# The first chunk of each feed-forward in row tiles of at most 256 rows

## What was changed

The first chunk (`j` = 0) of each feed-forward cuts every row tile into pieces of at most 256 rows: 512 into 256 + 256, 384 into 256 + 128, 320 into 256 + 64, 264 into 256 + 8. The other 21 chunks keep their tiles.

```diff
                     w = load_w("gu%d_%d" % (layer, j))
                     a = pA.get("a", stream[0])
                     act.append(a)
-                    for lo, n in tl:
+                    for lo, n in tl if j else [(lo + i, min(256, n - i)) for lo, n in tl for i in range(0, n, 256)]:
                         ob = over(st, lo, n, bl)
                         bg, bu = bank(), bank()
                         for b, o in ((bg, 0), (bu, 1024)):
```

## The computation

```
for l in range(2):
    h = rms(x, norm_mix[l])
    x = x + mixer[l](h)          # l = 0: windowed attention + chunked gating; l = 1: HGRN2 scan
    h = rms(x, norm_ffn[l])
    x = x + (silu(h @ w_gate[l]) * (h @ w_up[l])) @ w_down[l]
```

## The kernel as it stood

| what | value |
|---|---|
| time, median of 2 runs | 1673.77 us (1672.48 to 1675.06) |
| profiled execution, its own time | 1672.46 us |
| its span on the slowest core (core 1) | 1670.9 us |
| spans of the 8 cores | 1634.1 to 1670.9 us |
| TensorE matmuls busy | 1613.6 us, 97% |
| VectorE busy | 1002.5 us, 60% |
| ScalarE busy | 621.3 us, 37% |
| GpSimd busy | 451.9 us, 27% |
| gate and up matmuls (line 1066) busy | 687.2 us, 4224 matmuls |
| down matmuls (line 1086) busy | 328.4 us, 1452 matmuls |

### One profiled run, no edit

How to read it: one execution, slowest core, us unless ns; L and a number is a source line. 1 busy time by engine, 2 the same in 40 slices (tenths; PEclk the granted TensorE clock), 3 DMA queues, 4 the chain that set the end, 5 groups by cost and what they waited for, 6 DMA issues and landing times.

```text
span 1670.9 us, 35194 instructions; the slowest of 8 cores (1634.1 to 1670.9 us)
## 1 busy us (share of the span) xinstructions
PE 1613.6 (97%) x11831; PEld 985.1 (59%) x11831; DVE 1002.5 (60%) x2124; ACT 621.3 (37%) x1161; POOL 451.9 (27%) x775
## 2 busy tenths in 40 slices
PE   6899999999999999999999999999999999999998
PEld 3454444775657666466565676665564477676443
DVE  6763544775646877456644755478777567654333
ACT  3833412654315654233321432244542265422100
POOL 5341112211222323232221412224443322122110
PEclk9888889999999999999999999999999999999999
DMA  9797698997969989979699897989779555455542
GB/s 201 153 148 107 106 157 160 169 145 120 182 124 164 194 147 206 158 177 214 174 207 201 192 209 157 203 142 211 211 155 248 162 145 136 114 162 183 180 160 73
DMA packets 77999, 278.14 MB, mean 166 GB/s; under 512 B 8848, under 2 KB 10544, under 8 KB 77792
## 3 DMA queue, kind: packets, MB, share of 16 engines
q0 software_dynamic: 56544, 204.50, 65.8%
q1 hardware_dynamic: 14848, 53.51, 9.3%
q10 hardware_dynamic: 6432, 17.88, 2.9%
HBM read 368.60 MB, written 50.36 MB: 251 GB/s over the span
## 4 chain that ended last, share of the span: by engine, by line
PE 89%; issue 3%; DVE 3%; ACT 2%; DMA 1%; POOL 1%; ACTq 0%; DVEq 0%; POOLq 0%; SPq 0%
PE bank L1066 38%; PE bank L1086 19%; PE bank L791 11%; PE bank L1126 6%; PE bank L1157 3%; PE bank L1208 3%; PE bank L940 2%; PE bank L782 1%; PE bank L1005 1%; DMA X<-sin 1%; POOL st L663 1%; PE bank L1020 1%; DMA nks<-p 1%; DVE hT L785 0%; PE bank L1273 0%
## 5 line engine op out<-in xcount | busy, mean ns | idle before, releaser
L1066 PE MATMUL bank<-hT,wt 128*128 128x264 bf16 (+3 forms) x4224 | 687.2, 319 | 3.9 <-DVE hT L785 2.3
L1066 PEld LDWEIGHTS bank<-hT,wt 128*128 128x128 bf16 x4224 | 412.0, 99 | 232.8 <-issue 48.2
L1086 PE MATMUL bank<-wt,af 128*128 128x512 bf16 x1452 | 328.4, 382 | 2.8 <-DVE af L1072 1.6
L650 POOL DMA_DIRECT2D wt<-wall x272 | 154.1, 568 | 618.9 <-PE bank L1066 194.7
L1070 ACT ACTIVATE ft<-bank 128x320 f32<-128x320 f32 (+3 forms) x264 | 122.3, 465 | 421.6 <-PE bank L1066 401.8
L1071 DVE SCALAR_TENSOR_TENSOR ft<-ft,bank 128x320 f32<-128x320 f32 (+3 forms) x264 | 137.0, 521 | 201.0 <-ACT ft L1070 200.0
L1086 PEld LDWEIGHTS bank<-wt,af 128*128 128x128 bf16 x1452 | 140.4, 98 | 168.1 <-issue 18.2
L1092 DVE SCALAR_TENSOR_TENSOR X<-bank,X 128x512 f32<-128x512 f32 (+1 forms) x140 | 93.0, 666 | 149.6 <-PE bank L1086 147.5
L1072 DVE TENSOR_TENSOR af<-ft,bank 128x320 bf16<-128x320 f32 (+3 forms) x264 | 137.4, 521 | 60.3 <-PE bank L1066 43.4
L648 POOL DMA_DIRECT2D wt<-wsc x124 | 68.5, 554 | 264.6 <-PE bank L1066 115.3
L663 POOL TENSOR_TENSOR st<-st,mhalf 128x1 f32<-128x1 f32 (+5 forms) x153 | 130.1, 851 | 20.4 <-POOL st L662 0.4
(11 more groups left out here) (212 smaller groups left out, 1683.8 us busy)
## 6 DMA issues: line engine op xcount, KB each, us to landing
wt<-wall POOLq DMA_DIRECT2D x252, 512.0 KB, 9.7
wt<-wsc POOLq DMA_DIRECT2D x112, 512.0 KB, 6.4
wsc<-wt SPq DMA_DIRECT2D x52, 512.0 KB, 9.9
X<-xin SPq DMA_DIRECT2D x18, 512.0 KB, 10.4
y<-X ACTq DMA_DIRECT2D x16, 512.0 KB, 8.3
X<-sin SPq DMA_DIRECT2D x16, 512.0 KB, 7.5
sts<-X ACTq DMA_DIRECT2D x16, 512.0 KB, 6.7
wt<-wall POOLq DMA_DIRECT2D x20, 384.0 KB, 8.5
```

The costliest lines, as they stand in the source:

```text
L650: S.op("pool", lambda e: e.dma_start(out=b.ap[:, 0:cols], in_=wall[g][:, 0:cols]), w=[b], dma=b, nbytes=512 * cols, lead=lead, prio=prio)
L1066: i = e.matmul(b.ap[:, 0:n], lhsT=w.ap[:, o + k * 128:o + k * 128 + 128], rhs=hT[st.par][:, k, lo:lo + n], start=(k == 0), stop=(k == 7))
L1086: i = e.matmul(b.ap[0:n], lhsT=act[k].ap[:, st.sl(blk)], rhs=w[k // 4].ap[:, (k % 4) * 512:(k % 4) * 512 + 512], start=(k == 0), stop=(k = ...
```

## Forecast, written ahead of the run

The prediction took TensorE, busy for 97% of the span, to bound the kernel. Its terms, 4.9 + 1 - 2.3 = 3.6 us slower, gave 1677 us, with a range of 1663 to 1689 us at 8 chances in 10.

## Measured

Faster: a run takes 1.3% less time than it did.

The first comparison gave 1676.62 us (median of 11 executions, 1648.02 to 1843.6) against 1672.12 us for the kernel before (10 executions), and a ratio of 0.9865 with a 95% interval of 0.9842 to 0.9888: faster by 1.35%. That ratio can't be understood without this: the comparison leaves out executions more than 1.5% above their own kernel's fastest, so that of the changed kernel only 1648.02 and 1649.58 us stay in, with every core at a mean granted clock of 0.99 or more, and these are set against nine executions of the kernel before (1667.82 to 1675.06 us) that, to judge by their times, all ended with two cores of one die held at a lower clock. Run again in a later session, in which both kernels mostly kept the full clock, the changed kernel took 1650.57 us against 1645.02 us, a ratio of 1.0033, interval 1.0021 to 1.0046: slower by a third of a per cent.

A forecast was written before the change was run, and what follows sets the result against it.

The forecast's parts named there:

- more TensorE work: First chunks of the eight feed-forwards: cutting their tiles adds 192 matmuls, together 4.9 us more on TensorE.
- stalls: 12 more tiles need 24 banks and two shared temporaries, and every engine's order is laid out anew: estimated 1 us slower.
- start-up wait: Before a gate-up matmul, TensorE waits once for a late normalised block: 2.3 us, nearly all the change can remove.
- the level from which to count: Whole kernel before the change: 1673.8 us, the time used as base in the 1644 us clock case.
- the strongest way to the other side: Cores 0 and 1 keep the others' clock under the new matmul order: near 1644 us; no separate chance given.
- The remainders of 64 and 8 columns: Gate-up matmuls left by cutting tiles of 320 and 264 in first chunks: priced at 48 ns each.

## Looking back

### Why the prediction was near in its sum and wrong on the outcome

**The outcome.** The forecast was 1677 us, slightly slower, from 4.9 us more TensorE work, 1 us of stalls and 2.3 us of start-up wait removed. The first comparison read 1676.62 us as a median, and yet faster by 1.35% as a ratio (0.9865). The main cause of that ratio is TensorE's clock and not the change: when two cores of one die sit at 0.81 of full speed from about 85 to 250 us, they end near 1670 us, 30 us after the others. The profiled execution of the kernel before had such a pair, all its ten timed executions ended at 1667.8 us or later, and those of the changed kernel did without the pair twice, at 1648.02 and 1649.58 us. The eight that had it took 1677.0 us in the median, 5.2 us over the 1671.8 us of nine executions before (all but one of 1698.98 us). Run again in a later session, the unchanged kernel ended at 1643 to 1645 us in its usual execution, and the change measured 1.0033 (1.0021 to 1.0046): it makes the kernel slower by a third of a per cent.

**Why the clock is not the change's doing.** The clock falls to 0.81 between 80 and 90 us; the first changed matmul starts at 109.41 us, and up to it the two programs are the same, operation by operation. It fell on cores 0 and 1 with the old program and on cores 2 and 3 with the new one. With the cut in stages C and D alone, which leaves the first 800 us as they were, two of 12 executions had a held-back pair; with the cut in A and B alone five of 12; with the whole change, in the same session, none of six; and the unchanged kernel had cores held back like that in one of 42 (there all four of a die), and in four of 11 in a third session (twice all four of a die). These counts are too small to order the kernels, but they show both kinds of execution with and without an early change. What decides which pair is held back, and when, stays open. The second session ran on another chip than the third, and the chip of the first is not on record, so a difference between chips was not told apart from chance.

**The step that failed.** The prediction took 1673.77 us as the level from which to count, as if it belonged to the kernel. It did name the clock as the strongest way to the other side and priced it at 1644 us, near the 1648.02 and 1649.58 us that were measured; but it let the clock come back only if the new order of matmuls brought it, and left that time outside its range of 1663 to 1689 us. The runs show the clock changing from one execution to the next of the same program. The prediction had the clue in hand: core 1 at 1670.9 us and clock 0.973, core 2 at 1636.8 us and 0.997. It read 0.973 as a mean of 2.4 and 1.2 GHz; the stretches show 0.81 for some 160 us. A level that rests on two cores of eight, while six with the same program end 30 us earlier, is not a property of the kernel; the forecast should have been made for the cores at full clock, and the chance of an execution without the pair should have been far larger.

**The sum at full clock.** Cores at full clock (a mean granted clock of 0.99 or more) went from 1638.8 to 1642.95 us, 4.2 us slower, and the slowest of eight, where all were at full clock, from 1644.73 to 1649.95 us, 5.2 us; forecast was 3.6 us. The size is near, but two of its three terms are not, and they miss in opposite directions; that the sum came out near is in part luck:

- More TensorE work: forecast 4.9 us. The gate and up matmuls of the two slowest cores show 673.5 against 671.8 us, 1.7 us. The remainders of 64 and 8 columns were priced at 48 ns each, busy time over count of other short matmuls, which counts the tail of each short run in full. From start to start in the changed kernel they take 29 and 25 ns, and with 109 ns at 256 columns against 112 at 264 and 136 at 320 all the cuts together come to 1.7 us. TensorE's busy time as a whole grew by 3.8 us (1581.7 to 1585.5 us); part of the rest is a stretch of 6.8 us at a granted clock of 0.50 after a wait on the one core, against 3.4 us on the other.
- The start-up wait: forecast 2.3 us less. The wait of TensorE for a late normalised block went from 2.3 to 0.4 us, nearly as forecast, at the start of the last feed-forward. But TensorE's idle time as a whole grew, by 1.6 us in the same two cores: what was won there was lost at other places.
- Stalls: forecast 1 us, an estimate without a row behind it. With 1.6 us more idle time in all and 1.9 us of the start-up wait gone, the other stalls grew by 3.5 us. The largest new wait took 5.8 us on a core: in the new order ScalarE squares rows of stage C before the logarithms of stage B's scan, and stands for their loads. It does not make up the mean cost, for around it, from 515 to 560 us, TensorE was idle for 3.2 us before and 3.1 us after (mean of six cores). Holding the squares back behind the logarithms gave 1645.15 us at full clock, 2 us more, but waits of 2.8 to 3.9 us came in its place on three cores, so that run settles nothing about the wait by itself.

**What stays open.** With the cut in stages C and D alone cores took 1 us more: some 1.5 us of matmuls and 1.9 us of start-up wait removed, so that about 1.4 us came from elsewhere. With the cut in A and B alone they took 4 us more, with some 0.2 us of matmuls. In the traces of the whole change TensorE's idle time grew by 1.0 us between 665 and 865 us, by 0.5 us to 1045 us and by 1.3 us to 1300 us (mean of six cores, places shifted by a few us). That fits a new layout of the operations with small stalls in many places; no single place was shown to hold the cost.

### What to carry to other kernels

Look at the clock and the span of every core before taking a time as the base; if two cores of eight are 2% late at a lower clock, count from the others, and compare cores at full clock. A smaller first tile gains little where another stream fills the engine: the start wait it removed was 2.3 us of 1640, at the last feed-forward, while every cut adds matmuls to the engine that sets the time. Price a short matmul from the start of one to the start of the next: busy time over count gave 48 ns where 29 and 25 ns were paid. Where one scheduler lays out all engines, a change of a few operations moves waits elsewhere by as much as it removes, so terms of 2 us can be forecast only as a spread.

### What was not expected of the hardware

Two cores of a die were held at 0.81 of TensorE's full clock for some 160 us, while the other two cores of the same die had 1.00 in the same stretch; from 250 us on they had 1.00 again, with TensorE busy for 10 of 10 us as before. In most executions with that loss it was two cores, in four of the later sessions all four of a die. In 17 of the 90 executions of the later sessions a whole die was lower still in its mean over the span, down to 0.81 at 1935 us. The Trainium skill, page "TensorE: Matmul & The Clock Gate", section "Seeing it yourself", tells of a peak-current limiter that takes a whole die to 13/16 (0.81) of the clock under dense matmuls on three of its cores. The figure of 0.81 agrees with these traces; that it takes the whole die fits those 17 executions, but not the traces here, with 1.00 on the two other cores, nor the many executions in which all eight cores ran the same matmuls at a mean of 0.99 and more.

A matmul of 8 columns with new weights each time took 25 ns of TensorE from its start to the next one's and one of 64 columns 29 ns, so a remainder of 8 rows costs about a quarter of a 256-row tile (109 ns).
